# A decoder trunk on one core: expert rows u and v side by side, one gather per slot, one stream of dots, GELU and sums

### Which function is being tuned?

```python
def block(args):              # 128 tokens; idb, gb: 128 slots each
    xb, idb, gb = args
    u = jnp.take(u_tab, idb, axis=0)
    v = jnp.take(v_tab, idb, axis=0)
    act = jax.nn.gelu(jnp.einsum('nkd,nd->nk', u, xb)) * gb
    return jnp.einsum('nk,nkd->nd', act, v)
```

### Which lines change?

Rows of u and v of an expert lie side by side in one table, so that one gather per slot brings 8 KB per token. A slot goes in one stream through the dot on VectorE, the GELU on ScalarE (two slots at a time), a 128x128 diagonal that VectorE makes from the identity, the GELU's result and the gate, and matmuls on TensorE that sum the v half into PSUM banks 4 and 5. The ring has 6 buffers of 8 KB per partition, each freed by its slot's last matmul. `lhs`, the transposes of weights and ids, and the second half of each tile's gathers are gone. The choice is cut into steps for pairs of heads, and these steps and the mixers' are placed after given slots of a tile on each engine. The diff is cut to the experts, the constants of the order, and parts of the loops; the mixers' arithmetic is the same, with other PSUM banks and a place in the loop for each step.

```diff
-BUFS = 9
+BUFS = 6
+DIAGS = 4
...
+    STEPS = (6, 8, 10, 12, 14, 18)
+    def step(self, dve, p, g, at):
+        if at == self.STEPS[0]:
+            self.candidates(dve, g)
+        if at == self.STEPS[1]:
+            self.greatest(dve, g)
+        if at == self.STEPS[2]:
+            self.places(dve, g)
+        if at == self.STEPS[3]:
+            self.picked(dve, g)
+        if at == self.STEPS[4]:
+            self.numbers(dve, p, g)
+        if at == self.STEPS[5]:
+            self.gates(dve, p, g)
...
+        self.uv, self.gain, self.ring = (A["uv0"], A["uv1"]), gain_rows, ring
...
+        self.diagonal = room.sb("diagonal", [P, DIAGS, P])
...
     def pool(self, pool):
         nc = self.nc
-        nc.gpsimd.memset(self.lhs[:], 0.0).then_inc(self.cleared, 1)
         for p in range(2 * NT):
             for k in range(HK):
-                n = p * 2 * P + k
+                n = p * HK + k
                 if k % (2 * PK) == 0:
                     pool.wait_ge(self.choice.chosen, p * self.choice.PAIRS + k // (2 * PK) + 1)
-                self.free(pool, n)
-                nc.gpsimd.indirect_dma_start(self.ring[n % self.bufs], None, self.u[p // NT],
+                if n >= self.bufs:
+                    pool.wait_ge(self.v_done, n - self.bufs + 1)
+                nc.gpsimd.indirect_dma_start(self.ring[n % self.bufs], None, self.uv[p // NT],
                                              bass.IndirectOffsetOnAxis(self.choice.idi[:, p % 2, k:k + 1], 0)).then_inc(
                                                  self.landed[n % self.bufs], 16)
-            pool.wait_ge(self.ids, p + 1)
...
-                nc.gpsimd.indirect_dma_start(self.ring[n % self.bufs], None, self.v[p // NT],
...
     def dot(self, dve, p, k):
-        n = p * 2 * P + k
-        self.land(dve, n)
-        row = self.ring[n % self.bufs].rearrange("p (a d) -> p a d", a=2)
+        n = p * HK + k
+        dve.wait_ge(self.landed[n % self.bufs], (n // self.bufs + 1) * 16)
...
+    def activate(self, act, p, m):
+        act.wait_ge(self.dotted, p * HK + 2 * m + 2)
+        self.nc.scalar.activation(self.act_out[:, 2 * m:2 * m + 2], self.hid[:, 2 * m:2 * m + 2], ACT.Gelu_apprx_tanh).then_inc(self.gelued, 1)
+    def place(self, dve, p, m):
+        dve.wait_ge(self.gelued, p * HK // 2 + m + 1)
+        if m % PK == 0:
+            dve.wait_ge(self.choice.gated, p * self.choice.PAIRS + m // PK + 1)
+        for k in (2 * m, 2 * m + 1):
+            n = p * HK + k
+            if n >= DIAGS:
+                dve.wait_ge(self.v_done, n - DIAGS + 1)
+            self.nc.vector.tensor_scalar(self.diagonal[:, n % DIAGS], self.ident[:], self.act_out[:, k:k + 1],
+                                         self.choice.gate[:, p % 2, k:k + 1], ALU.mult, ALU.mult).then_inc(self.placed, 1)
     def add(self, dve, p):
-        dve.wait_ge(self.v_done, (p + 1) * P)
...
-        n, t = p * 2 * P + P + k, self.ORDER[k]
-        if k == 0:
-            pe.wait_ge(self.placed, p + 1)
-        self.land(pe, n)
-        j, q = divmod(t, GROUP)
-        for a in range(2):
-            last = self.nc.tensor.matmul(self.ps[j * GROUP:(j + 1) * GROUP, 6 + a], self.lhs[:, t * GROUP:(t + 1) * GROUP],
-                                         self.ring[n % self.bufs][:, a * T:(a + 1) * T], start=q == 0, stop=q == GROUP - 1)
+        n = p * HK + k
+        if k == 0 and p:
+            pe.wait_ge(self.added, p)
+        pe.wait_ge(self.placed, n + 1)
+        wide = T if k == 0 else BC
+        for a in range(D // wide):
+            at = a * wide
+            last = self.nc.tensor.matmul(self.ps[:, 4 + at // T, at % T:at % T + wide], self.diagonal[:, n % DIAGS],
+                                         self.ring[n % self.bufs][:, D + at:D + at + wide], start=k == 0, stop=k == HK - 1 and at % T + wide == T)
         last.then_inc(self.v_done, 1)
...
+EARLY = 10
+PAIR_AT = ((65, 81, 97, 113), (18, 66, 130, 150))
+ATT_AT = 84
...
+def head_at(q, i):
+    return PAIR_AT[1][i // 2] + 3 * (i % 2) if q % 2 else 61 + 8 * i
+def sights(p, k):
+    return [(q, at) for q, at in ((p + 1, k), (p, k + HK)) if 0 < q < 2 * NT]
...
+                for k in range(0 if p else EARLY, HK):
                     experts.dot(dve, p, k)
+                    if p and k == 2:
+                        experts.add(dve, p - 1)
+                    if k % 2 == 0 and k:
+                        experts.place(dve, p, k // 2 - 1)
+                    elif k == 0:
+                        experts.place(dve, p - 1, HK // 2 - 1)
+                    for q, at in sights(p, k):
+                        for i in range(PH):
+                            if at == head_at(q, i):
+                                if q % 2:
+                                    choice.head(dve, q % NT, i)
+                                else:
+                                    tail, half = tails[q - 1]
+                                    tail.rank_dve(dve, half, i)
+                        for g in range(choice.PAIRS):
+                            choice.step(dve, q, g, at - PAIR_AT[q % 2][g])
...
+                        if k in (36, 38, 40, 42):
+                            mix1.conv_dve(dve, hf, 0, (k - 36) // 2)
+                        if k in (50, 52, 54, 56):
+                            mix1.conv_dve(dve, hf, 1, (k - 50) // 2)
...
+                for k in range(0 if p else 4, HK):
                     experts.sum_rows(pe, p, k)
                     if p == 0:
+                        if k < 80:
+                            for x in later(k):
+                                mix0.in_piece(pe, 1, x)
...
-        "u0": x["peer_u"][0],
-        "u1": x["peer_u"][1],
-        "v0": x["peer_v"][0],
-        "v1": x["peer_v"][1],
+        "uv0": np.concatenate([x["peer_u"][0], x["peer_v"][0]], axis=1),
+        "uv1": np.concatenate([x["peer_u"][1], x["peer_v"][1]], axis=1),
```

More of the change, by code:

```diff
@@ L116, with __init__ @@
     PAIRS = PH // 2
-    def __init__(self, nc, s, consts, scores, bank, room):
+    def __init__(self, nc, s, consts, scores, room):
         self.nc, self.iota, self.scores = nc, consts["iota"], scores
[L120 to L126, removed]
+        self.work = room.sb("work", [P, 2, NKEYS])
+        self.cv, self.ci, self.spare = (room.sb(f"cand_{x}", [P, 2, NCAND]) for x in ("sum", "id", "left"))
+        self.at = room.sb("cand_at", [P, NCAND])
+        self.pick = [room.sb(f"pick{k}", [P, PK, NCAND]) for k in range(2)]
         self.top = room.sb("top", [P, 2 * PH, PK])
@@ L165, in best_of @@
         self.link(dve, last)
-    def halves(self, dve, c, which):
-        self.best_of(dve, [(self.scores[:, c, a], self.work[:, a], self.top[:, a], self.topi[:, a]) for a in which])
     def positions(self):
[L171 to L220, removed]
+        self.nc.vector.tensor_copy(self.at[:], self.iota[:, 0:NCAND])
@@ L221, in pair, with head, candidates @@
+    def head(self, dve, c, i):
+        self.best_of(dve, [(self.scores[:, c, a], self.work[:, a % 2], self.top[:, a], self.topi[:, a]) for a in (2 * i, 2 * i + 1)])
+    def candidates(self, dve, g):
+        nc, halves = self.nc, slice(4 * g, 4 * g + 4)
         self.link(dve, nc.vector.tensor_copy(self.topf[:, halves], self.topi[:, halves]))
@@ L231, in pair @@
         self.link(dve, last)
[L232 to L242, removed]
@@ L244, in gates, with greatest @@
-    def gates(self, dve, p):
-        nc = self.nc
[L246 to L252, removed]
+    def greatest(self, dve, g):
+        heads = slice(2 * g, 2 * g + 2)
+        self.best_of(dve, [(self.cv[:, k], self.spare[:, k], self.best[:, 2 * g + k], self.posi[:, 2 * g + k]) for k in range(2)])
+        self.link(dve, self.nc.vector.tensor_copy(self.posf[:, heads], self.posi[:, heads]))
@@ new lines, in places, with picked @@
+    def places(self, dve, g):
+        at = self.at[:].unsqueeze(1).to_broadcast([P, PK, NCAND])
+        for k in range(2):
+            pos = self.posf[:, 2 * g + k].unsqueeze(2).to_broadcast([P, PK, NCAND])
+            last = self.nc.vector.tensor_tensor(self.pick[k][:], pos, at, ALU.is_equal)
+        self.link(dve, last)
+    def picked(self, dve, g):
+        for k in range(2):
+            ids = self.ci[:, k].unsqueeze(1).to_broadcast([P, PK, NCAND])
+            last = self.nc.vector.tensor_tensor(self.pick[k][:], self.pick[k][:], ids, ALU.mult)
+        self.link(dve, last)
@@ new lines, in numbers @@
+    def numbers(self, dve, p, g):
+        nc = self.nc
+        for k in range(2):
+            h = 2 * g + k
+            last = nc.vector.tensor_reduce(self.idf[:, h * PK:(h + 1) * PK], self.pick[k][:], AX.X, ALU.add)
+        self.link(dve, last)
+        slots, heads = slice(2 * g * PK, (2 * g + 2) * PK), slice(2 * g, 2 * g + 2)
+        nc.vector.tensor_copy(self.idi[:, p % 2, slots], self.idf[:, slots]).then_inc(self.chosen, 1)
+        first = self.best[:, heads, 0:1].to_broadcast([P, 2, PK - 1])
```

(194 more changed lines are left out.)

548 lines of the change are left out of this document (254 added, 294 removed).

### Where does the old version spend its time?

The page is one execution under the profiler, slowest core; times in us unless marked ns, Lnnn a source line. Parts: engine busy times, 40 slices in busy tenths (PEclk is TensorE's granted clock), DMA queues, the critical chain, the costliest instruction groups (busy, mean ns, idle before and its releaser), DMA issues.

```text
span 3094.6 us, 23884 instructions
## 1 busy us (share of the span) xinstructions
PE 1985.4 (64%) x7944; PEld 983.6 (32%) x7944; DVE 1840.7 (59%) x4796; ACT 279.5 (9%) x534; POOL 1937.8 (63%) x2053
## 2 busy tenths in 40 slices
PE   8899429977797409972299506993099305950299
PEld 6787302346341302441143301442043001210022
DVE  1249785298316899159715799338915799149700
ACT  3221000021000101200000100201000000000000
POOL 0014567666666677666666677766757777777675
PEclk9899759957899759996699757996599657985699
DMA  5248999999999999999999999999999999999998
GB/s 188 89 173 333 411 403 409 396 399 400 399 397 408 411 410 394 403 410 410 392 401 400 410 410 395 401 410 411 409 390 397 409 409 394 409 408 409 400 409 355
DMA packets 314043, 1181.71 MB, mean 382 GB/s; under 512 B 35760, under 2 KB 36288, under 8 KB 302400
## 3 DMA queue, kind: packets, MB, share of 16 engines
q0 software_dynamic: 294912, 1073.87, 87.6%
q1 hardware_dynamic: 19008, 106.31, 8.8%
HBM read 1177.95 MB, written 2.10 MB: 381 GB/s over the span
## 4 chain that ended last, share of the span: by engine, by line
PE 42%; DMA 33%; DVE 11%; POOL 8%; issue 5%; ACT 1%; SPq 0%; POOLq 0%; DVEq 0%; ACTq 0%
PE main_bank L362 30%; DMA main_ring<-in_u,main_idi 26%; DVE main_ring L328 8%; DMA main_ring<-in_v,main_id_by_slot 7%; POOL main_ring L293 6%; PE main_bank L398 6%; PE main_bank L396 2%; POOL main_ring L300 2%; PE main_bank L567 1%; PE main_bank L771 1%; PE main_bank L1174 0%; DVE main_resid L343 0%; DVE main_bank L320 0%; DVE main_att_s L958 0%; PE main_bank L755 0%
## 5 line engine op out<-in xcount | busy, mean ns | idle before, releaser
L293 POOL DMA_INDIRECT main_ring<-in_u,main_idi x1024 | 962.6, 940 | 686.1 <-DVE main_hid L328 327.9
L328 DVE CUSTOM_DVE_ANT_0 main_ring<-main_ring,main_bank 128x1024 f32<-128x1024 f32 x1024 | 1232.9, 1219 | 119.4 <-DMA main_ring<-in_u,main_idi 84.6
L300 POOL DMA_INDIRECT main_ring<-in_v,main_id_by_slot x1024 | 971.4, 949 | 452.4 <-PE main_bank L362 254.4
L362 PE MATMUL main_bank<-main_ring,main_lhs 128*32 128x512 f32 x4096 | 1146.1, 611 | 26.2 <-DMA main_ring<-in_v,main_id_by_slot 22.0
L352 PE MATMUL main_bank<-main_ident,main_act_out 128*128 128x128 f32 x8 | 3.8, 476 | 921.4 <-DVE main_act_out L338 921.4
L362 PEld LDWEIGHTS main_bank<-main_ring,main_lhs 128*32 128x32 f32 x4096 | 305.8, 110 | 794.9 <-issue 550.5
L398 PE MATMUL main_bank<-main_xT,main_w_block 128*128 128x256 f32 x1408 | 334.7, 390 | 15.5 <-ACT main_xT L434 10.1
L398 PEld LDWEIGHTS main_bank<-main_xT,main_w_block 128*128 128x128 f32 x1408 | 264.3, 193 | 109.1 <-issue 57.0
L352 PEld LDWEIGHTS main_bank<-main_ident,main_act_out 128*128 128x128 f32 x8 | 1.5, 183 | 923.5 <-DVE main_act_out L338 923.5
L343 DVE TENSOR_TENSOR main_resid<-main_bank,main_resid 128x1024 f32<-128x1024 f32 x8 | 9.8, 1224 | 394.5 <-PE main_bank L362 394.5
L153 DVE MAX8 main_top<-main_scores 128x8 f32<-128x128 f32 x128 | 28.3, 281 | 327.8 <-ACT main_scores L520 327.7
(11 more groups left out here) (203 smaller groups left out, 1273.1 us busy)
## 6 DMA issues: line engine op xcount, KB each, us to landing
main_w_block<-in_w_query SPq DMA_DIRECT2D x32, 1024.0 KB, 7.9
main_w_block<-in_w_ab SPq DMA_DIRECT2D x24, 1024.0 KB, 5.7
main_ring<-in_u,main_idi POOLq DMA_INDIRECT x1024
main_ring<-in_v,main_id_by_slot POOLq DMA_INDIRECT x1024
main_w_block<-in_w_c_in SPq DMA_DIRECT2D x16, 1024.0 KB, 8.4
main_w_block<-in_w_out SPq DMA_DIRECT2D x8, 1024.0 KB, 6.3
main_w_block<-in_w_c_out SPq DMA_DIRECT2D x8, 1024.0 KB, 7.9
main_att_bias<-in_att_bias SPq DMA_DIRECT2D x16, 256.0 KB, 5.1
```

The costliest lines, as they stand in the source:

```text
L293: nc.gpsimd.indirect_dma_start(self.ring[n % self.bufs], None, self.u[p // NT], bass.IndirectOffsetOnAxis(self.choice.idi[:, p % 2, k:k + ...
L300: nc.gpsimd.indirect_dma_start(self.ring[n % self.bufs], None, self.v[p // NT], bass.IndirectOffsetOnAxis(self.idT[:, p % 2, t:t + 1], 0)) ...
L328: self.nc.vector.tensor_tensor_reduce(out=row, in0=row, in1=self.ps[:, 6:8], scale=1.0, scalar=0.0, op0=ALU.mult, op1=ALU.add, accum_out=s ...
L362: last = self.nc.tensor.matmul(self.ps[j * GROUP:(j + 1) * GROUP, 6 + a], self.lhs[:, t * GROUP:(t + 1) * GROUP], self.ring[n % self.bufs] ...
```

### How long did it take before?

| | |
|---|---|
| time, median of 3 runs | 3095.13 us (3091.22 to 3095.82) |
| the profiled execution | 3096.48 us, its span 3094.6 us |
| busy, TensorE (PE) | 1985.4 us, 64% |
| busy, VectorE (DVE) | 1840.7 us, 59% |
| busy, GpSimd (POOL) | 1937.8 us, 63% |
| busy, ScalarE (ACT) | 279.5 us, 9% |
| moved by DMA | 1181.71 MB, mean 382 GB/s |
| gathers of u: issues, time on GpSimd | 1024, 962.6 us |
| gathers of v: issues, time on GpSimd | 1024, 971.4 us |
| TensorE on the sums of v | 4096 matmuls, 1146.1 us |
| VectorE on the dots | 1024, 1232.9 us |

### What did the forecast say?

The prediction took the DMA gathers to bound the kernel, with 410 GB/s as ceiling. From 3095 us it took 42 for a faster stream, added 15 at the start and 5 for the last slot: about 3073 us, range 2990 to 3190.

### What happened to the run time?

New time over old: 1.100, so slower.

The changed kernel takes 3406.32 us (median of 8 runs, 3388.93 to 3409.43), the kernel before 3095.83 us beside it. The ratio is 1.100, with a 95% interval of 1.098 to 1.102: 310 us slower, far above the range of 2990 to 3190 us.

What follows compares the result with a forecast made beforehand.

Steps and rivals of the forecast that it cites:

- The DMA engines bound the kernel and the bytes stay the same, so little can be gained.: Whole stream: 1073.87 MB of gathers at a 410 GB/s ceiling is 2619 us; from 280 us on, 42 us less.
- Six buffers hold 15 us, and each is held some 8 us, so there is room.: Ring: a slot lasts 2.56 us at 410 GB/s; holding spans two more dots, GELU, a diagonal and four matmuls.
- TensorE's new sums cost 4096 matmuls, about 975 us.: TensorE: loses 1146 us, gains 4096 matmuls of 256 columns at 0.24 us, about 975 us; room enough.
- The strongest way to be slower: VectorE's bursts hold back dots, the ring drains, about 3200 us.: VectorE and ring: engines idle 5% of the stream, about 3200 us; slower overall had chance 0.41.
- 15 us lost at the start, 5 us for the longer last slot.: Start and end: ring slots wait for matmuls instead of dots, 15 us added; longer last slot, 5 us added.
- 1024 diagonals at 0.28 us, 287 us on VectorE.: VectorE: diagonals priced as 128-element operations add 287 us to 1840.7 us, about 69% of the span.

### Why was the prediction wrong?

The main cause of the 310 us is the ring: a buffer was taken for 18.5 us per round, six of them could then feed a slot every 3.08 us, and the DMA engines moved 368 GB/s instead of 403. With one buffer more, and nothing else of the work changed, the kernel took 3094.5 us, which gives back all of the loss. With six buffers, and the GELU and the diagonal made for each slot by itself, which holds a buffer 2.2 us less, it took 3126.5 us.

- *The DMA engines bound the kernel and the bytes stay the same, so little can be gained.* Right as a ceiling. With seven buffers, and GELU and diagonal slot by slot, the rate was 412 GB/s and the kernel took 3059.9 us, 1.1% less than before. The changed kernel itself did not reach it: it moved 368.
- *Six buffers hold 15 us, and each is held some 8 us, so there is room.* This step failed. It compared the hold alone with the ring's 15 us and left out the way from issue to landing, which is 5.3 us at the least and 8.0 in the median here. And the hold was too small: about 10.5 us after the landing, GpSimd's turn included. The sum is 18.5 us against 15.4 at 410 GB/s.
- *TensorE's new sums cost 4096 matmuls, about 975 us.* Mis-sized by two. It took 0.24 us for a matmul, which is the price of a record of the trace (1408 records in 334.7 us), but each float32 matmul of these sums stands as two records: the old sums were 2048 matmuls in the program and 4096 records in the page, the new ones are 4080 (a tile's first slot has two, of 512 columns) and 8160 records, with 2082.8 us. Of itself this did not set the time: with seven buffers the kernel made all of them and was as fast as before. But it lengthened the hold: 1.9 us a slot at the full clock, and the second of a pair waits for the first. With three quarters of the sums left out, which makes about the TensorE time that was forecast (974 us of records), the kernel took 3204 us; so about 200 of the 310 us hang on this price, and at about the price that was forecast the change still loses 3.6%. (The granted clock was lower in that kernel, 0.70 for 0.95 between 400 and 2800 us, so it stands for the price and not for the number of matmuls.) On such products the Trainium skill, "FP8 and Floating Point Precision", section "TensorE Precision Notes", says that true FP32 makes four passes through the array. The trace agrees in size: 16 records, eight matmuls of 256 columns, in 3.72 us at a granted clock of 1.00 are 0.465 us each, and four times 256 columns at 2.4 GHz would be 0.43, an estimate.
- *The strongest way to be slower: VectorE's bursts hold back dots, the ring drains, about 3200 us.* The ring did drain, but it needed no bursts: in the last tile, with no choice and no mixer, the gathers moved 357 GB/s where the kernel before had 410 in its last sums, a larger loss than in the middle (341 for 379). Waiting in pairs and the long round were enough.
- *15 us lost at the start, 5 us for the longer last slot.* Right in size: 261 GB/s instead of 309 between 200 and 320 us are about 14 us, and from the last issue of a gather to the end it took 25.1 us instead of 18.7. Why the start is slower no run separates; with seven buffers it moved 278 GB/s.
- *1024 diagonals at 0.28 us, 287 us on VectorE.* Close: 309.0 us. VectorE had room.

Both parts of the round could have been seen ahead. The order of the instructions on VectorE tells how many dots a buffer waits for, and the page before had 7.9 us from issue to landing for a weight block of the same 1 MB:

```profile
main_w_block<-in_w_query SPq DMA_DIRECT2D x32, 1024.0 KB, 7.9
```

On the way from issue to landing, which the forecast left out, the Trainium skill, "DMA: Bandwidth & Descriptors", section "Anatomy of one DMA — SWDGE (gpsimd) path", gives a fixed cost of about 2.0 us for a DMA beside its bytes. By its formula a gather of 1 MB would take about 4.4 us, an estimate. The traces show more: the shortest from issue to landing was 5.3 us, and the median 8.0 with six buffers and up to 11.1 with seven.

What stays open is why some packets take longer while the ring runs dry; the runs show that the mean rises for both sizes while the median stays, not what the slow ones wait for.

### What carries over to other kernels?

Before a ring's buffers are merged or kept longer, write down a buffer's whole round, from issue to landing plus from landing to release, and divide it by the time of a slot at full DMA rate: that is the number of buffers needed, and it needs some to spare, because a fuller queue made the landing later here (8.0 us with six buffers, 8.9 with seven). When several engines each wait for another and none is full, look for the resource that goes round between them, and try one more of it before anything else. When pricing a new matmul, check how many records of the trace one matmul of the program makes.

### What did the runs show of the hardware?

- Rows of 8 KB were a little cheaper than two of 4 KB when the queue was kept full: 320 ns for a row with seven buffers and slot by slot (85.7% of 3054.8 us times 16 over 131072) against 331 for two in the kernel before, and the rate was 412 GB/s where it was 403. The changed kernel, whose ring ran dry, took 342 ns, so the gain could not be seen in it.
- When work was taken from TensorE, what was left ran slower: with a quarter of the sums its granted clock was 0.70 in the mean of the middle, and 0.50 between 2900 and 3100 us, the lower level of 1.2 GHz, where four records took 2.08 us; at the full clock, 2.4 GHz, sixteen took 3.72.
- A gather's issue on GpSimd cost the same for 4 KB rows as for 8 KB rows (medians of 936 and 937 ns for the two gathers of 4 KB rows, 936 for one of 8 KB), so halving their number gave GpSimd back 940 us. It was worth nothing here, since GpSimd waited for buffers.
